# Two modulation products of the first chunk placed after its key scores, and one spill copy placed after the first scores

## The chip, the cores and the metric

One core of one Trainium2 chip runs the whole program. The metric is the device time of one execution in microseconds. A core has five engines that run side by side and wait for each other by semaphores: TensorE (PE; PEld is its weight load), VectorE (DVE), ScalarE (ACT), GpSimd (POOL) and SyncE (SP). SP and POOL issue the transfers, which 16 DMA engines carry out.

## The reference

One decoder layer for 512 prompt positions and 8 sample rows. The part that matters here, cut to its core:

```python
mod = jax.nn.silu(c) @ lp['w_mod'] + lp['b_mod']
sh1, sc1, gt1, sh2, sc2, gt2 = jnp.split(mod, 6, axis=-1)
...
x1 = x + gt1[:, None, :] * (merged @ lp['w_out'])
h2 = modulate(rmsnorm(x1, lp['g_norm2']), sh2, sc2)
x2 = x1 + gt2[:, None, :] * peer(h2, lp['w_pq'], lp['sub_keys'], lp['u_tab'], lp['v_tab'])
...
# peer: queries, scores of 2 x 128 keys per head, best 16 pairs, 128 experts per token
q = (hf @ w_pq).reshape(n, PEER_HEADS, 2, PEER_DHALF)
s = jnp.einsum('nhsd,hskd->nhsk', q, sub_keys)
...
u = jnp.take(u_tab, ec, axis=0)      # rows of 1024 floats, gathered by expert
act = gelu(einsum('cd,ced->ce', hc, u))
vr = jnp.take(v_tab, ec, axis=0)
out = einsum('ce,ced->cd', gc * act, vr)
```

The last sixth of `mod`, `gt2`, is the gain on the result of the experts; it is used only when a finished tile of 128 tokens is written out.

## The kernel before

The tokens go through the dense layers in two chunks: chunk 0 has 256 tokens, chunk 1 has 256 and the 8 samples. The experts of a tile of 128 tokens are then gathered row by row: 520 gathers from `u_tab` and 520 from `v_tab`, each of 128 rows of 4 KB, issued by POOL. VectorE forms a dot product for each u gather (L1930), TensorE sums the v rows (L1133). Nine places hold u rows and eight hold v rows, so POOL can only run ahead of these two by that much.

All dense work is written as one list of *products* (`NO`), each a group of matmuls that ends in one of five banks of PSUM, `acc0` to `acc4`, taken in turn. A product may take a bank only when the product five places earlier has been read out. Every engine walks this one list in order and does its share of each product. Until product `("first", 0)`, the key scores of the very first head, the list runs by itself. From there on (`PEER_FROM`) it is laced with the gathers: time is cut into *quarters*, in each of which POOL issues two u gathers and one to four v gathers, and the list `LIMITS` says up to which product the dense work may go in each quarter. The limits share out the products by an assumed cost (4.0 for a modulation product, 0.5 for its transposes, 3.6 for a block of weights).

The weights come as *pieces* of mostly 128 x 1024 floats into a ring of slots, issued by SP in the order in which the products use them (`load`, L599). Before `PEER_FROM` there are eleven slots; afterwards five, since the v rows need the others. A piece is issued when the last product that used its slot is through. SP takes its transfers strictly in order.

The vector `mod` is made by twelve products `("mod", i)`, each of which needs four pieces at once and ends on ScalarE, which copies it to `mrow[i]` (L1171); a product `("modT", i)` then transposes it (L811) and VectorE adds the bias (L1547). The table `MODS` says where in the list they stand. Products 10 and 11 make `gt2`.

The stretch of the change, in chunk 0: the eight `out` products give `x1`; the sum of its squares is made on TensorE (L823) and its root on ScalarE (L1193, product `norm`); VectorE takes the reciprocal, scales and modulates (L1553, L1555, L1570) and so gives `h2T`, row block by row block, to the `pq` products (L780), which make the queries. ScalarE copies each query block out (L1383). TensorE also transposes `x1` into token rows (`rowsx` 0 to 3, L932), which ScalarE copies to one of three spill buffers (L1271), and SP stores from there (L619). A spill buffer can be filled again when its store has landed. The key scores of the first head (`first`, L942) use queries 0 and 1; ScalarE copies them (L1387), VectorE ranks them (L1950 and on), and the first gather follows.

Of the kernel before, what the change touches and what calls it, by code (L numbers as in the profile page):

```python
# [16 lines left out]
P = 128  # L17
# [50 lines left out]
CT = 2  # L68
# [9 lines left out]
for _name, _w in (("ident", P), ("ones", P), ("mask", 2 * P), ("iota", TOPK), ("gsel", NKV), ("turn", P), ("sel16", P),  # L78
# [18 lines left out]
NMODS = 6 * DC // 4  # L97
# [3 lines left out]
        "scores": [("mod", 8)], ("o", 0): [("modT", 8), ("mod", 9)], ("o", 1): [("modT", 9)],  # L101
        "norm": [("mod", 10), ("mod", 11)], "rows": [("modT", 10), ("modT", 11)]}


def _plan():
# [22 lines left out]
    def chunk(ch):  # L128
# [49 lines left out]
        product(ch, "norm", 1, (), 3.5)  # L178
        mods(ch, "norm")
        for i in range(2 * (CT + ch)):  # L180
            product(ch, "rowsx", i, (), 1.0)
        mods(ch, "rows")
        for pair in range(PH // 2):
            for c in range(4 * pair, 4 * pair + 4):
                block(ch, "pq", c)
                if ch == 0 and c == 1:
                    product(0, "first", 0, (("keys", 0),), 0.5)
            for t in range(CT + ch):
                product(ch, "keys", (CT + ch) * pair + t, (("keys", pair),), 0.9)
            for i in range(0 if pair else 2 * (CT + ch)):  # L190
                product(ch, "rowsh", i, (), 1.0)
            if pair == 1:
                if ch:
                    product(ch, "spread", 0, (), 0.9)
                    product(ch, "spread", 1, (), 0.9)
                else:
                    product(1, "norm", 0, (), 3.5)
        for i in range(2):
            product(ch, "gt2", i, (), 0.9)
# [157 lines left out]
def peer_program(nc, X, Wd, O):  # L357
    ctx = ExitStack()
    with ctx:
# [54 lines left out]
        cond = area(A_COND, DC * 32, DC)  # L414
        mrow = [area(A_U + i * P, P) for i in range(NMODS)]
        xT = area(A_XC, CW, DC)
# [342 lines left out]
        def _(pe):  # L759
# [200 lines left out]
            def chunk(ch):  # L960
# [96 lines left out]
                else:  # L1057
                    pe.wait_ge(s_sq, ch * 2 * DC + 2 * DC)
                    square_sum(ch, 1, squares2)
                yield from modulations(ch, "norm")  # L1060
                yield from token_rows(ch, "rowsx", x1)
                yield from modulations(ch, "rows")
                for pair in range(PH // 2):
# [9 lines left out]
                    if pair == 1:  # L1073
# [8 lines left out]
                        else:  # L1082
                            yield NO[1, "norm", 0]
                            first_norm(1)
                for h in range(2):
                    yield NO[ch, "gt2", h]
# [65 lines left out]
        def _(act):  # L1152
# [120 lines left out]
            def chunk(ch):  # L1273
# [100 lines left out]
                root(ch, 1)  # L1374
                yield from modulations(ch, "norm")
                for i in range(2 * (CT + ch)):
                    yield NO[ch, "rowsx", i]
                    spill_rows(ch, "rowsx", i, rows_of(i // 2))
                for pair in range(PH // 2):
                    for c in range(4 * pair, 4 * pair + 4):  # L1380
# [3 lines left out]
                        if ch == 0 and c == 1:  # L1384
                            yield NO[0, "first", 0]
                            a = take(0, "first", 0)
                            release(act.copy(stage[0], a[:, 0:2 * NKEYS]), 0, "first", 0)  # L1387
                    for t in range(CT + ch):
                        m = (CT + ch) * pair + t
                        yield NO[ch, "keys", m]  # L1390
                        spill_rows(ch, "keys", m, rows_of(t))
# [6 lines left out]
                    if pair == 1:  # L1398
# [5 lines left out]
                        else:  # L1404
                            first_norm_squares(1)
                            yield NO[1, "norm", 0]
                            root(1, 0)

            def dense():
# [101 lines left out]
        def _(dve):  # L1511
# [266 lines left out]
            def chunk(ch):  # L1778
# [107 lines left out]
                modulate(ch, 3 * DC, h2T, h2T)  # L1886
                yield from modulations(ch, "rows")
                if ch == 0:
                    yield NO[1, "norm", 0]
                    scale_rows(1, 0, xT, xT, rstd)  # L1890
                for h in range(2):
                    yield NO[ch, "gt2", h]
# [385 lines left out]
```

## Time and profile before

| | us |
|---|---|
| median of 3 runs | 2034.86 |
| the three runs | 2034.47, 2040.5, 2034.86 |
| span of the profiled execution, first to last instruction | 2031.9 |
| busy in the span: PE, DVE, POOL, ACT | 1347.4, 1282.3, 1158.4, 555.6 |
| bytes moved in the span | 701.81 MB |
| first gather issued at | 382.82 |

The profiled execution has no time of its own beside its span; 2031.9 lies 3.0 below the median of the runs, and this is taken for what lies before the first and after the last instruction.

How to read the rows further down. In the chain of waits and in a timeline a row begins with the start and the length in us; a timeline names the engine, the line, output and input and how many instructions were merged, and in brackets how long the engine stood idle before and what it waited for. `x16` of an fp32 matmul are eight matmuls of two passes. In a table by stretches a row has the stretch and its length, then for PE, PEld, DVE, ACT and POOL the busy time and, in brackets, the instructions, and at the end the granted TensorE clock as a share of full speed, the busy share of the 16 DMA engines, and GB/s.

### The profile page before, as it was taken

What the parts mean: (1) busy time and instruction counts of PE and PEld (TensorE: products, weight loads), DVE (VectorE), ACT (ScalarE), POOL (GpSimd) and SP (SyncE); (2) the same over time, 40 slices, a digit from 0 to 9 for tenths busy, and PEclk for the clock granted to TensorE, in tenths of its full rate; (3) what the DMA queues carried; (4) which work ended last, traced back from release to release, by engine and by line L of the source; (5) the groups of instructions that cost most, each with busy time, mean ns of one, the idle gap of its engine ahead of it and who ended that gap; (6) DMA issues with size and microseconds to landing.
All of it is one profiled execution on the core that took longest, in us unless ns stands there. A gap on an engine that the chain in (4) does not pass through costs nothing.

```text
span 2031.9 us, 23255 instructions
## 1 busy us (share of the span) xinstructions
PE 1347.4 (66%) x7318; PEld 869.4 (43%) x7318; DVE 1282.3 (63%) x3168; ACT 555.6 (27%) x1518; POOL 1158.4 (57%) x1062
## 2 busy tenths in 40 slices
PE   6998999748786787898877684443444444534344
PEld 5886899636554555666655452110111111101111
DVE  3365345577888888667767656566667656655640
ACT  2446423132354245122213222112112112211110
POOL 0100100356665565667666767777777777777774
PEclk9999999979889888889989887556566567655667
DMA  9755345799999888999999999999999999999997
GB/s 367 263 169 200 114 158 196 265 348 372 407 366 400 331 325 312 398 378 395 409 406 409 409 404 378 379 387 390 380 389 374 389 377 383 358 377 368 382 403 298
DMA packets 202440, 701.81 MB, mean 345 GB/s; under 512 B 22568, under 2 KB 32368, under 8 KB 202032
## 3 DMA queue, kind: packets, MB, share of 16 engines
q0 software_dynamic: 149760, 545.33, 69.5%
q1 hardware_dynamic: 52560, 155.02, 21.0%
q8 instruction: 59, 0.97, 0.2%
q14 instruction: 61, 0.50, 0.1%
HBM read 691.26 MB, written 11.06 MB: 346 GB/s over the span
## 4 chain that ended last, share of the span: by engine, by line
PE 25%; issue 20%; POOL 18%; DMA 17%; DVE 16%; ACT 3%; POOLq 1%; SPq 0%; DVEq 0%; ACTq 0%
POOL arena L2091 18%; DMA arena<-in_v_tab,pku 13%; PE acc L780 9%; PE y L1133 5%; DVE arena L1930 5%; DMA arena<-in_u_tab,pku 2%; PE acc L838 2%; PE acc L792 2%; PE acc L793 2%; PE acc L794 2%; ACT arena L1227 1%; DVE arena L1666 1%; PE acc L807 1%; DMA arena<-w_mod 1%; PE acc L854 1%
## 5 line engine op out<-in xcount | busy, mean ns | idle before, releaser
L1930 DVE CUSTOM_DVE_ANT_0 arena<-arena 128x1024 f32<-128x1024 f32 x520 | 627.3, 1223 | 368.2 <-DMA arena<-in_u_tab,pku 361.2
L2091 POOL DMA_INDIRECT arena<-in_u_tab,pku x520 | 579.4, 1114 | 349.1 <-issue 155.6
L1133 PE MATMUL y<-arena 128*32 128x512 f32 x2080 | 412.9, 907 | 539.3 <-DMA arena<-in_v_tab,pku 538.4
L2091 POOL DMA_INDIRECT arena<-in_v_tab,pku x520 | 564.0, 1085 | 269.5 <-issue 153.4
L780 PE MATMUL acc<-arena 128*128 128x264 f32 (+1 forms) x2304 | 544.3, 394 | 16.7 <-ACT arena L1243 7.6
L780 PEld LDWEIGHTS acc<-arena 128*128 128x128 f32 x2304 | 443.1, 195 | 120.7 <-issue 48.5
L1133 PEld LDWEIGHTS y<-arena 128*32 128x32 f32 x2080 | 82.1, 143 | 772.3 <-issue 770.3
L1465 ACT CAST pku<-turned 128x8 uint32<-128x8 f32 x64 | 10.3, 160 | 368.5 <-PE turned L1117 368.5
L1447 ACT ACTIVATE pk<-pk 128x1 f32<-128x1 f32 x520 | 103.6, 281 | 2.1
L1116 PE MATMUL turned<-arena 128*128 128x256 f32 x128 | 59.4, 556 | 63.1 <-DVE arena L2006 63.0
L2134 POOL TENSOR_TENSOR o_lo<-arena,o_hi 128x256 fp32r<-128x256 f32 x8 | 6.6, 859 | 156.7 <-ACT o_hi L1346 156.7
L1444 ACT ACT_TABLE_LOAD x37 | 47.5, 1283 | 155.9 <-issue 104.0
L1116 PEld LDWEIGHTS turned<-arena 128*128 128x128 f32 x128 | 26.6, 252 | 132.1 <-DVE arena L2006 68.7
L1444 ACT ACTIVATE pk<-pk 128x8 f32<-128x8 f32 x65 | 13.6, 209 | 203.0 <-DVE pk L1930 189.9
L1252 ACT ACTIVATE arena<-acc 128x256 f32<-128x256 f32 (+1 forms) x32 | 12.4, 386 | 151.1 <-PE acc L780 88.9
L838 PE MATMUL acc<-arena 128*128 128x256 f32 (+1 forms) x208 | 49.5, 396 | 5.6 <-DVE arena L1635 5.6
L1578 DVE SCALAR_TENSOR_TENSOR arena<-arena,par 128x256 f32<-128x256 f32 x60 | 29.1, 485 | 34.0 <-ACT arena L1286 32.6
L1746 DVE TENSOR_TENSOR w_lo<-arena,w_hi 128x1024 fp32r<-128x1024 f32 x32 | 39.1, 1228 | 14.4 <-ACT w_hi L1186 13.2
L1738 DVE SCALAR_TENSOR_TENSOR arena<-arena,acc 128x256 f32<-128x256 f32 (+1 forms) x16 | 6.8, 425 | 64.8 <-PE acc L780 64.8
L838 PEld LDWEIGHTS acc<-arena 128*128 128x128 f32 x208 | 39.7, 194 | 15.7 <-issue 9.8
L2124 POOL MEMSET arena<- 128x1536 f32 x2 | 2.8, 1387 | 75.5 <-DVEq L1789 75.5
L1950 DVE MAX8 pk<-arena 128x8 f32<-128x128 f32 x132 | 38.7, 294 | 11.0 <-ACT arena L1387 7.6
(246 smaller groups left out, 1823.4 us busy)
## 6 DMA issues: line engine op xcount, KB each, us to landing
arena<-w_mod SPq DMA_DIRECT2D x48, 512.0 KB, 5.4
arena<-w_pq SPq DMA_DIRECT2D x32, 512.0 KB, 7.0
arena<-w_xr SPq DMA_DIRECT2D x20, 512.0 KB, 7.6
arena<-w_qk SPq DMA_DIRECT2D x20, 512.0 KB, 7.1
arena<-w_gr SPq DMA_DIRECT2D x20, 512.0 KB, 7.4
arena<-w_rnn SPq DMA_DIRECT2D x16, 640.0 KB, 4.1
arena<-in_u_tab,pku POOLq DMA_INDIRECT x520, 7.8
arena<-in_v_tab,pku POOLq DMA_INDIRECT x520, 6.9
```

What stands on the lines that cost most here:

```text
L780: mm = pe.matmul(a[:, 0:n], w[:, k, :], rhs[:, k, 0:n], start=(k == 0), stop=(k == ks - 1))
L792: pe.matmul(a[:, 0:CP], w1[:, k, :], hi[:, k, :], start=(k == 0), stop=False)
L793: pe.matmul(a[:, 0:CP], w1[:, k, :], lo[:, k, :], start=False, stop=False)
L794: mm = pe.matmul(a[:, 0:CP], w2[:, k, :], hi[:, k, :], start=False, stop=(k == DC - 1))
L838: mm = pe.matmul(a[:, 0:n], w[:, gate, i, :], xc[:, k, 0:n], start=(i == 0), stop=(i == len(BAND[j]) - 1))
L1116: pe.matmul(turned[:, 0:SLOT * 32], apart[n % 2][:, P:2 * P], to_rows, start=True, stop=True)
L1133: mm = pe.matmul(y[rows, h, :], spread[g % NTURN][:, 32 * j:32 * j + 32], rows_v[j][:, h * 512:(h + 1) * 512], start=first and (g != SAMPL ...
L1444: act.activation(gl, dots[g % 2], ACT.Gelu).then_inc(s_gl, 1)
L1447: ins = act.activation(wcol[at][:, j:j + 1], gl[:, j:j + 1], ACT.Copy, scale=gains[:, j:j + 1])
L1746: dve.tensor_tensor(w_lo[PIECE_SLOT[p]], ring[PIECE_SLOT[p]][:, 0:D].rearrange("p (k n) -> p k n", k=DC), w_hi[n % NHI].bitcast(F32), ALU. ...
L1930: dve.tensor_tensor_reduce(u_row[place], u_row[place], h_of[o], 1.0, 0.0, ALU.mult, ALU.add, dots[g % 2][:, j:j + 1]).then_inc(s_urd, 1)
L2091: pool.indirect_dma_start(out=row, out_offset=None, in_=table, in_offset=bass.IndirectOffsetOnAxis(ap=idx, axis=0), **more).then_inc(signa ...
```

## The change

The modulation products 10 and 11 and their transposes leave their places around `rowsx` and go to a new place, `"gains"`, behind the last key scores of chunk 0, ahead of the products `gt2` that need them. Their eight pieces of weights move with them, past the sixteen `pq` pieces. Two of the row buffers `mrow` move to another part of memory. On ScalarE the copy of the last `rowsx` product (number 3) is done behind the copy of the first scores; on TensorE that product stays where it is.

```diff
-        "norm": [("mod", 10), ("mod", 11)], "rows": [("modT", 10), ("modT", 11)]}
+        "gains": [("mod", 10), ("mod", 11), ("modT", 10), ("modT", 11)]}
...
         product(ch, "norm", 1, (), 3.5)
-        mods(ch, "norm")
         for i in range(2 * (CT + ch)):
             product(ch, "rowsx", i, (), 1.0)
-        mods(ch, "rows")
         for pair in range(PH // 2):
             for c in range(4 * pair, 4 * pair + 4):
                 block(ch, "pq", c)
...
                     product(1, "norm", 0, (), 3.5)
+        mods(ch, "gains")
         for i in range(2):
             product(ch, "gt2", i, (), 0.9)
...
-        mrow = [area(A_U + i * P, P) for i in range(NMODS)]
+        mrow = [area(A_U + i * P, P) for i in range(NMODS - 2)] + [area(A_Y + 256 + i * P, P) for i in range(2)]
...
-                yield from modulations(ch, "norm")
-                for i in range(2 * (CT + ch)):
+                late = [] if ch else [2 * CT - 1]
+                for i in range(2 * (CT + ch) - len(late)):
                     yield NO[ch, "rowsx", i]
                     spill_rows(ch, "rowsx", i, rows_of(i // 2))
                 for pair in range(PH // 2):
...
                             release(act.copy(stage[0], a[:, 0:2 * NKEYS]), 0, "first", 0)
+                            for i in late:
+                                spill_rows(0, "rowsx", i)
```

The same calls of `modulations` move in the programs of TensorE, ScalarE and VectorE.

What it does to the order, at three places. TensorE between the last sum of squares and the first key scores; in the kernel before, L807 are the modulation products, L932 the `rowsx` transposes, L811 the transposes of the modulation, L780 the queries 0 and 1, L942 the first scores:

```order
L823 MATMUL turned<-arena,const 128x256 x2
L807 MATMUL acc<-arena 32x128 x64
L932 MATMUL acc<-const,arena 128x128 x16
L811 MATMUL acc<-const,arena 128x128 x2
L780 MATMUL acc<-arena 128x256 x16
L942 MATMUL acc<-arena 128x128 x2
```

In the changed kernel the same operations stand one line number lower:

```order
L822 MATMUL turned<-arena,const 128x256 x2
L931 MATMUL acc<-const,arena 128x128 x16
L779 MATMUL acc<-arena 128x256 x16
L941 MATMUL acc<-arena 128x128 x2
```

The 64 and the 2 matmuls of the modulation are gone from here; nothing stands between the transposes and the queries.

TensorE at the end of chunk 0's part of the list, before: L956 are the last key scores, L1133 sums of v rows, L1095 the `gt2` products, L1116 and L1117 turn the indices of the next v gathers, and L780 is now the first block of chunk 1.

```order
L956 MATMUL acc<-arena 128x128 x8
L1133 MATMUL y<-arena 32x512 x8
L1095 MATMUL acc<-const,mod 128x128 x8
L1116 MATMUL turned<-arena 128x256
L1117 MATMUL turned<-arena 128x8
L780 MATMUL acc<-arena 128x264 x24
```

And in the changed kernel, where L955 are the last key scores, L1131 the sums, L1114 and L1115 the turning and L1093 `gt2`:

```order
L955 MATMUL acc<-arena 128x128 x8
L1131 MATMUL y<-arena 32x512 x8
L806 MATMUL acc<-arena 32x128 x32
L1114 MATMUL turned<-arena 128x256
L1115 MATMUL turned<-arena 128x8
L806 MATMUL acc<-arena 32x128 x32
L810 MATMUL acc<-const,arena 128x128 x2
L1093 MATMUL acc<-const,mod 128x128 x8
L779 MATMUL acc<-arena 128x264 x8
```

The two modulation products (L806) now stand in two quarters, between the sums and `gt2`.

SP's transfers at the same place, before (L599 loads weights, L619 stores key scores, L699 fetches them for the ranking):

```order
L599 DMA arena<-w_pq 128x1024 x4
L619 DMA key_rows<-arena 128x512
L699 DMA arena<-key_rows 128x256
L619 DMA key_rows<-arena 128x512
L599 DMA arena<-w_keys 128x512
L599 DMA arena<-w_xr 128x1024 x4
L619 DMA key_rows<-arena 128x512 x2
L599 DMA arena<-w_xr 128x1024 x4
```

And in the changed kernel, with all of these line numbers one lower:

```order
L598 DMA arena<-w_pq 128x1024 x4
L618 DMA key_rows<-arena 128x512 x2
L598 DMA arena<-w_keys 128x512
L698 DMA arena<-key_rows 128x256
L598 DMA arena<-w_mod 128x1024 x4
L618 DMA key_rows<-arena 128x512 x2
L598 DMA arena<-w_mod 128x1024 x4
L598 DMA arena<-w_xr 128x1024 x6
```

Eight loads of `w_mod` come in ahead of those of chunk 1's first weights (`w_xr`). By the slots, the fourth piece of product 10 waits for the last `pq` product, the first piece of product 11 for the last key scores, the other three for product 10, and of `w_xr` the first waits for product 10 and the next four for product 11.

## Rows read from the trace of the kernel before

**Rows 1.** The page's slices (40 equal ones): DMA busy share in tenths, GB/s.

```profile
DMA  9755345799999888999999999999999999999997
GB/s 367 263 169 200 114 158 196 265 348 372 407 366 400 331 325 312 398 378 395 409 406 409 409 404 378 379 387 390 380 389 374 389 377 383 358 377 368 382 403 298
```

**Rows 2.** Chain of waits, from the last sum of squares to the first ranking.

```profile
356.22 3.63 PE acc L807 x128
...
361.09 8.60 DMA x_rows<-arena
369.76 0.59 ACT arena L1271
...
370.77 0.70 PE acc L942 x4
371.49 0.38 ACT arena L1387
371.89 0.31 DVE pk L1950
```

**Rows 3.** Timeline of PE over the same stretch.

```profile
356.15 3.70 PE L807 MATMUL acc<-arena 128*32 128x128 f32 x128
359.79 1.97 PE L932 MATMUL acc<-const,arena 128*128 128x128 f32 x16
361.59 0.38 PE L811 MATMUL acc<-const,arena 128*128 128x128 f32 x2
362.00 7.14 PE L780 MATMUL acc<-arena 128*128 128x256 f32 x32
```

**Rows 4.** Timeline of ACT over the same stretch.

```profile
356.26 0.47 ACT L1193 ACTIVATE arena<-turned,par 128x256 f32<-128x256 f32 x1 [0.85 <-PE turned L823]
...
370.25 0.65 ACT L1383 COPY arena<-acc 128x256 f32<-128x256 f32 x2
```

**Rows 5.** Timeline of DVE over the same stretch.

```profile
356.84 1.75 DVE L1553 RECIPROCAL arena<-arena 128x256 f32<-128x256 f32 x1 [2.00 <-ACT arena L1193]
358.63 2.77 DVE L1555 TENSOR_TENSOR arena<-arena 128x256 f32<-128x256 f32 x8
361.44 2.67 DVE L1570 TENSOR_SCALAR arena<-arena,mod 128x256 f32<-128x256 f32 x8
```

**Rows 6.** Timeline of PE later on: the same sums after a short and a longer idle.

```profile
1215.98 1.92 PE L1133 MATMUL y<-arena 128*32 128x512 f32 x16 [1.42 <-DMA arena<-in_v_tab,pku]
...
1225.88 3.64 PE L1133 MATMUL y<-arena 128*32 128x512 f32 x16 [3.56 <-DMA arena<-in_v_tab,pku]
```

**Rows 7.** DMA issues from 320 to 356 us: count, KB each, median us to landing.

```profile
arena<-w_mod SPq DMA_DIRECT2D x8, 512.0 KB, 3.8
```

**Rows 8.** Table by stretches, while most of the eight pieces are loaded now.

```profile
320.00:340.00 20.00, 20.00 (x167) 19.89 (x167) 14.18 (x23) 10.06 (x13) 0.00 (x0) 1.00 0.67 226
```

**Rows 9.** Table by stretches of 10 us, around the new place.

```profile
460.00:470.00 10.00, 10.00 (x62) 7.56 (x61) 9.82 (x19) 1.88 (x6) 6.24 (x5) 1.00 0.73 237
...
490.00:500.00 10.00, 8.11 (x45) 4.86 (x46) 6.87 (x18) 2.12 (x5) 6.01 (x7) 0.80 1.03 409
...
560.00:570.00 10.00, 10.00 (x49) 4.96 (x42) 7.26 (x23) 2.90 (x12) 3.74 (x4) 0.89 0.74 285
570.00:580.00 10.00, 10.00 (x53) 7.11 (x53) 9.79 (x24) 7.11 (x16) 8.48 (x6) 1.00 0.91 319
```

**Rows 10.** Timeline of PE around the new place.

```profile
482.83 2.02 PE L956 MATMUL acc<-arena 128*128 128x128 f32 x16 [0.66 <-ACT arena L1383]
490.42 3.63 PE L1133 MATMUL y<-arena 128*32 128x512 f32 x16 [5.57 <-DMA arena<-in_v_tab,pku]
493.98 2.05 PE L1095 MATMUL acc<-const,mod 128*128 128x128 f32 x16
...
498.06 10.92 PE L780 MATMUL acc<-arena 128*128 128x264 f32 x48 [1.47 <-DVE arena L1570]
```

**Rows 11.** Landing times of the weight loads (L599) from 440 to 570 us.

```profile
DMA to landing us min/median/max: 3.2/6.8/8.5
```

More of the change, by code:

```diff
@@ L1059, in chunk @@
                     square_sum(ch, 1, squares2)
-                yield from modulations(ch, "norm")
                 yield from token_rows(ch, "rowsx", x1)
-                yield from modulations(ch, "rows")
                 for pair in range(PH // 2):
@@ L1084, in chunk @@
                             first_norm(1)
+                yield from modulations(ch, "gains")
                 for h in range(2):
@@ L1374, in chunk @@
                 root(ch, 1)
-                yield from modulations(ch, "norm")
-                for i in range(2 * (CT + ch)):
+                late = [] if ch else [2 * CT - 1]
+                for i in range(2 * (CT + ch) - len(late)):
                     yield NO[ch, "rowsx", i]
@@ L1407, in chunk @@
                             root(1, 0)
+                yield from modulations(ch, "gains")
             def dense():
@@ L1886, in chunk @@
                 modulate(ch, 3 * DC, h2T, h2T)
-                yield from modulations(ch, "rows")
                 if ch == 0:
@@ L1890, in chunk @@
                     scale_rows(1, 0, xT, xT, rstd)
+                yield from modulations(ch, "gains")
                 for h in range(2):
```

## Prediction

> **What bounds the kernel now.** I read the page's slices first. The gathers begin in the eighth slice (382.82 us). From the ninth on the DMA engines are nine tenths busy or more in all slices but the last and three near 700 us, mostly at 350 to 410 GB/s; from the second to the eighth they have room [rows 1]. So the program is two programs: a dense part of some 380 us in which the transfers are mostly covered, and a gather part of 1650 us that goes at the pace of the DMA engines. A microsecond saved ahead of the first gather is a microsecond saved, if it is on the path to that gather; a megabyte moved behind it is paid for.
>
> Next comes the chain of waits over the stretch of the change [rows 2]. It goes through the two modulation products (3.63 us), the `rowsx` copies, the store of a spill buffer (8.60) for which the copy of `rowsx` 3 waits, that copy (0.59), the first scores and their copy, and reaches VectorE's ranking at 371.89. Added up, the pieces that the change takes off this chain are 3.63 + 8.60 + 0.59 = 12.8 us. But a chain shows only the wait that ended last, so the last step was to read the engines' timelines, to see how far behind the second chain ends.
>
> **Ahead of the first gather.** The second chain starts from the same sum of squares: ScalarE's root at 356.26 for 0.47, VectorE's reciprocal 1.75, eight scalings 2.77, eight modulations 2.67 from 361.44 on [rows 4, 5]. None of these waits for the modulation products. TensorE starts the queries at 362.00, when the modulation's own transposes (0.38) end; the first block of `h2T` is there at about 361.44 + 2.67/8 = 361.8. So without the products the queries can start 0.2 us earlier, no more. They take 7.14 us for 32 passes, 0.22 each, as much as any passes here, so TensorE and not VectorE sets their pace: they end at 369.14 now [rows 3], and at about 368.95 after. The copy that waited for the spill is through at 369.76 + 0.59 = 370.35, only 1.2 us later [rows 2]. After the change ScalarE copies query 1 as soon as it is made (half of 0.65, to about 369.3); the step from that copy to the ranking stays as it is, 371.89 - (370.25 + 0.65) = 1.0 us by the timeline, up to 1.26 by the chain's own ends [rows 2, 4]. The ranking starts at about 370.5 instead of 371.89: a gain of 1.3 us out of the 12.8. The 3.70 + 0.38 us of products and transposes on TensorE go from a place where they lay beside VectorE's 7.2 us of normalising, at no cost.
>
> The other price is TensorE's clock. With the products gone TensorE has nothing to do from 356.22 + 1.97 = 358.2 until 361.8, 3.6 us. Later in this trace the same sixteen passes take 1.92 us after an idle of 1.42 and 3.64 after an idle of 3.56 [rows 6], the ratio of the levels 2.4 and 1.2 GHz. If that happens to the queries they lose the 1.7 us that these rows differ by; bounds are 0 and 7.14 (both products wholly at the low level). The idle is as long as the one in the row, so I take 1.7. Sum ahead of the gathers: -1.3 + 1.7 = +0.4 us, with ends at -1.3 and +5.8.
>
> The late copy costs nothing: ScalarE has its 0.59 us free while VectorE ranks. SP's store of `rowsx` 3 waits for it, and the loads of `pq` 4 and 5, now issued behind that store, go out near 371 instead of 358; landing takes at most 8.5 us [rows 11], so they are there by about 380, while TensorE still has queries 2 and 3 (another 7.14, the same work as [rows 3]), eight key scores and four row transposes to do. The edit to `mrow` moves a buffer and costs nothing.
>
> **Behind the last key scores.** The eight pieces are 8 x 512 KB = 4.19 MB [rows 7]. Now all eight are issued between 320 and 356 us [rows 7], where TensorE is busy without a break and the DMA engines are at 0.67 [rows 8]: they cost nothing there. In the changed kernel they go out when chunk 0's last queries are through, near 480 to 500 us, where the stretch 490 to 500 runs at a DMA share of 1.03 and 409 GB/s, as the whole of the stage does nearly everywhere [rows 9]. No transfer leaves the stage in exchange, since the five slots hold the same `pq` pieces ahead of the first gather in both kernels. At 410 GB/s the pieces take 4.19 / 0.410 = 10.2 us from the gathers. The lower bound is that they fill the dips: 460 to 470 at 0.73, 560 to 570 at 0.74, 570 to 580 at 0.91, together (0.30 + 0.29 + 0.12) x 10 = 7.1 us below 1.03 [rows 9], which would leave 3.1. The first dip is nearly over when the first slot comes free, and the other two are work of chunk 1, which the pieces delay, so that the dips move along with it; so I take the full 10.2.
>
> The Trainium skill ("DMA: Bandwidth & Descriptors", Specifications) gives a limit of about 358 GB/s from HBM for one core. By it the eight pieces would take 11.7 us, an estimate from that page; the stretch at 409 GB/s of gathers and weights, all from HBM, does not bear it out, and the sum goes by the row.
>
> The wait that comes with it: product 10 needs a piece whose slot the last `pq` product frees. TensorE ends the key scores at 484.85 and stands idle for 5.57 us for v rows until 490.42 anyway [rows 10], which covers a landing of 6.8 [rows 11] from just ahead of the scores' start at 482.83. Product 11 is worse off: three of its pieces go out only when product 10 is through, at about 494 + 1.9 = 496 (half of 3.70), and land by 503 to 504.5 [rows 3, 11]. Then follow product 11 (1.85), a copy, the transposes, `gt2` (2.05), and chunk 1's first block starts near 510 to 512 instead of 498.06 [rows 10]. Behind TensorE's wait in its queue stand the sums of v rows; VectorE, whose share of `gt2` and whose modulation of chunk 1's rows (L1570) come next in its list, stops too, with the dot products of the u rows behind. Meanwhile POOL fills the places that are free and the eight pieces and `w_xr` use the DMA engines, so this wait and the 10.2 us are mostly the same time. If the gathers run dry, one landing comes on top, up to 8.5. I add nothing for it and keep 18.7 as the upper end.
>
> Sum: span 2031.9 + 0.4 + 10.2 = 2042.5; with the 3.0 us by which the runs' median stands above the span, **2045.5 us**, 0.5% slower.
>
> **The rivals.**
> *The loads fill the dips.* 3.1 us instead of 10.2, and the clock does or doesn't fall: 2034.9 + 3.1 + (-1.3 or 0.4) = 2036.7 to 2038.4, inside 0.3%. For it: the DMA engines are not full everywhere in the stage, and the slices 14 to 16 (660 to 813 us) show eight tenths [rows 1]. Against: each dip is a wait of another engine, and delayed work delays the dip with it.
> *The gathers run dry.* TensorE and VectorE stop for product 11 long enough that nine u places and eight v places are all full: 2034.9 + 0.4 + 18.7 = 2054. It decides when POOL, between product 10 and chunk 1's first block, waits over 2 us for VectorE or TensorE.
> *Faster, by the chain of waits.* If the queries could start when the transposes end at 358.2 the full 12.8 us would come off, and with the loads hidden the time would be 2022. That needs `h2T` before 358.2, while VectorE begins its modulations at 361.44 [rows 5]; the point from which it decides is a DVE chain 3.6 us shorter than shown.
> *Nothing moves*: the 1.3 us and the loads cancel or hide, 2033.5 to 2035.
>
> **How the numbers follow.** The forecast has 0.48, the filled dips 0.24, the dry gathers 0.16, nothing moves 0.05, faster 0.07. A measurement of this kernel can tell about 0.3%, 6.1 us: faster is under 2028.8, slower over 2041. Faster gets 0.07; same gets the dips and the nothing, 0.29; slower the rest, 0.64. The range leaves out the faster rival and the tail behind the dry gathers, and reaches from 2034.5, where the filled dips meet no change, to the upper end of 2054.
>
> **What the profile would show.** Right: the first gather between 381 and 385 us, neither 12 us earlier nor later; queries 0 and 1 from 361.8 on with no spill wait on ScalarE; a granted clock under 1.00 in that stretch; loads of `w_mod` near 480 to 500; chunk 1's first block 10 us later or more; and the same GB/s as before from there on, so that the delay stays to the end. Wrong: the first gather before 379 us; or chunk 1's delay made up by 800 us, which would say that the DMA engines had room; or POOL idle for long near 500 us, which points to the dry gathers.

## The result, and the profile after

| | before | after |
|---|---|---|
| median of 10 runs each, side by side | 2036.55 us | 2048.32 us |
| ratio, 95% interval | | 1.0044 [1.0023, 1.0065] |
| span of the profiled execution | 2031.9 us | 2043.6 us |
| first gather | 382.82 us | 383.64 us |
| chunk 1's first block | 498.06 us | 518.05 us |

The change makes the kernel slower by 0.44%, 9.0 us (4.7 to 13.2). A second timing on another occasion, among the experiments below, gave 1.0073 [1.0043, 1.0104].

The profile of the changed kernel, in the order in which that of before was read. First the page's slices, DMA busy share and GB/s, beside [rows 1]:

```profile
DMA  9755354699999989899999999999999999999997
GB/s 367 269 164 194 114 164 132 246 348 386 408 365 391 365 304 336 334 409 405 409 406 410 408 403 387 382 379 392 388 396 376 370 373 381 338 400 386 371 391 291
```

The program is cut in two as before: room up to the eighth slice, nearly full DMA engines behind it. The seventh slice (307 to 358 us) fell from 196 to 132 GB/s, since the eight pieces are no longer loaded there. Loading less there buys nothing that can be seen: ScalarE's root, which ends that part, starts at 356.04, 358.33 and 356.48 us in the three profiles of the changed kernel, at 356.26 and 356.43 in the two of before.

Ahead of the first gather, TensorE's timeline and then ScalarE's, beside [rows 3] and [rows 4]:

```profile
355.84 1.91 PE L931 MATMUL acc<-const,arena 128*128 128x128 f32 x16
361.78 9.53 PE L779 MATMUL acc<-arena 128*128 128x256 f32 x32 [4.03 <-DVE arena L1571]
371.14 0.38 PE L941 MATMUL acc<-arena 128*128 128x128 f32 x2
```

```profile
356.04 0.47 ACT L1191 ACTIVATE arena<-turned,par 128x256 f32<-128x256 f32 x1 [0.85 <-PE turned L822]
356.48 1.56 ACT L1269 COPY arena<-acc 128x512 f32<-128x512 f32 x3
367.89 0.37 ACT L1381 COPY arena<-acc 128x256 f32<-128x256 f32 x1 [9.85 <-PE acc L779]
371.35 0.37 ACT L1381 COPY arena<-acc 128x256 f32<-128x256 f32 x1 [3.08 <-PE acc L779]
372.30 0.37 ACT L1385 COPY arena<-acc 128x256 f32<-128x256 f32 x1 [0.58 <-PE acc L941]
372.56 0.59 ACT L1269 COPY arena<-acc 128x512 f32<-128x512 f32 x1
```

The products and the wait for the spill are gone, and still the queries begin at 361.78, as before: what releases them is VectorE's modulation (L1571). They now follow an idle of 4.03 us and take 9.53 instead of 7.14. The table by stretches (columns as in [rows 9]; the last three are granted clock, DMA share, GB/s) splits them in two:

```profile
361.78:366.50 4.72, 4.72 (x11) 3.82 (x12) 2.11 (x7) 0.00 (x0) 0.00 (x0) 0.50 0.43 165
367.00:371.31 4.31, 4.31 (x22) 3.79 (x21) 0.00 (x0) 0.37 (x1) 0.00 (x0) 1.00 0.00 0
```

The first 4.72 us ran at the lower of the two levels, the rest at full clock; half of 4.72 is 2.36, about the loss of 2.39. The reader can measure this stretch from ScalarE's root, which starts both: root to first gather is 383.64 - 356.04 = 27.60 us, before it was 382.82 - 356.26 = 26.56.

Behind the last key scores, TensorE's timeline beside [rows 10]:

```profile
490.57 3.64 PE L1131 MATMUL y<-arena 128*32 128x512 f32 x16 [7.47 <-DMA arena<-in_v_tab,pku]
493.96 3.09 PE L806 MATMUL acc<-arena 128*32 128x128 f32 x64
...
509.25 3.64 PE L806 MATMUL acc<-arena 128*32 128x128 f32 x64 [11.45 <-DMA arena<-w_mod]
512.83 0.84 PE L810 MATMUL acc<-const,arena 128*128 128x128 f32 x2
513.59 2.05 PE L1093 MATMUL acc<-const,mod 128*128 128x128 f32 x16
518.05 3.80 PE L779 MATMUL acc<-arena 128*128 128x264 f32 x16 [2.41 <-DVE arena L1571]
```

The landing times of the weight loads (L598) from 440 to 570 us, which answers to [rows 11]:

```profile
DMA to landing us min/median/max: 5.0/7.0/14.6
```

The longest of them, 14.6, is a load of `w_xr` issued between 512.9 and 514.3, behind the eight pieces. The last two pieces of product 11, and the clock while it ran:

```profile
L598 SPq DMA_DIRECT2D arena<-w_mod x2: 430/430/431, 497.5 to 498.0; - x2
DMA to landing us min/median/max: 11.0/11.0/11.0
```

```profile
509.25:512.89 3.64, 3.64 (x65) 3.26 (x65) 0.00 (x0) 0.00 (x0) 0.45 (x1) 0.50 1.03 412
```

Product 11 waits 11.45 us for its pieces. VectorE stands behind it in the list, and POOL behind VectorE and TensorE; their timelines:

```profile
513.34 0.20 DVE L1548 TENSOR_TENSOR mod<-acc,par 128x36 f32<-128x36 f32 x1 [14.45 <-PE acc L810]
```

```profile
508.76 0.94 POOL L2092 DMA_INDIRECT arena<-in_u_tab,pku  x1 [0.30 <-issue]
524.57 0.94 POOL L2092 DMA_INDIRECT arena<-in_v_tab,pku  x1 [14.87 <-PE y L1131]
```

POOL issues nothing for 14.87 us. The table by stretches says whether the DMA engines starved:

```profile
356.00:366.00 10.00, 5.97 (x27) 4.96 (x25) 7.20 (x17) 2.00 (x4) 0.00 (x0) 0.69 0.73 244
490.00:500.00 10.00, 7.23 (x84) 4.40 (x84) 6.30 (x12) 2.39 (x6) 5.93 (x6) 0.67 1.03 414
500.00:510.00 10.00, 0.75 (x16) 0.78 (x20) 0.00 (x0) 0.00 (x0) 7.53 (x8) 0.50 1.03 411
510.00:520.00 10.00, 7.53 (x83) 6.35 (x76) 6.28 (x19) 3.35 (x11) 0.00 (x0) 0.83 1.03 408
520.00:530.00 10.00, 10.00 (x54) 7.12 (x53) 6.54 (x15) 2.35 (x6) 4.21 (x5) 1.00 1.03 407
```

They did not: from 490 to 530 the share is 1.03 throughout, with POOL at 0.00 in one of the stretches. What had been issued, gathers up to 508.76 and the pieces, kept the queues fed. That the wait cost no transfer time here is what this table shows; that the bytes did is for the experiments.

### The profile page after: what moved, and what is told of

Read it like the earlier page. It is cut to its first block, busy times and chain, and to the rows that moved or that the text cites. A ratio compares the mean times of both kernels' runs of the same rounds, so it can differ in the third digit from the quotient of the medians.

```text
span 2043.6 us, 23252 instructions
## 1 busy us (share of the span) xinstructions
PE 1351.4 (66%) x7318; PEld 872.4 (43%) x7318; DVE 1281.6 (63%) x3168; ACT 553.5 (27%) x1517; POOL 1160.1 (57%) x1062
## 4 chain that ended last, share of the span: by engine, by line
DMA 16%; POOL 15%; issue 14%; PE 11%; DVE 7%; ACT 2%; POOLq 0%; SPq 0%; ACTq 0%; DVEq 0%
POOL arena L2092 15%; DMA arena<-in_v_tab,pku 14%; PE y L1131 6%; PE acc L779 4%; DVE arena L1931 2%; DMA arena<-in_u_tab,pku 1%; DMA arena<-in_xT 1%; PE acc L919 0%; DVE arena L1667 0%; DVE pku L1952 0%; ACT arena L1225 0%; POOLq L2088 0%; PE turned L1114 0%; DVE pk L1951 0%; DVE pku L1964 0%
## 5 line engine op out<-in xcount | busy, mean ns | idle before, releaser
L1131 PE MATMUL y<-arena 128*32 128x512 f32 x2080 | 416.9, 914 | 527.6 <-DMA arena<-in_v_tab,pku 527.5
L779 PEld LDWEIGHTS acc<-arena 128*128 128x128 f32 x2304 | 443.7, 195 | 127.2 <-issue 56.0
L1131 PEld LDWEIGHTS y<-arena 128*32 128x32 f32 x2080 | 82.8, 143 | 758.6 <-issue 756.7
L1114 PE MATMUL turned<-arena 128*128 128x256 f32 x128 | 58.2, 545 | 60.2 <-DVE arena L2007 55.7
L1114 PEld LDWEIGHTS turned<-arena 128*128 128x128 f32 x128 | 26.3, 248 | 128.0 <-issue 67.5
L806 PE MATMUL acc<-arena 128*32 128x128 f32 x768 | 29.4, 317 | 28.5 <-DMA arena<-w_mod 28.5
L1747 DVE TENSOR_TENSOR w_lo<-arena,w_hi 128x1024 fp32r<-128x1024 f32 x32 | 39.1, 1228 | 14.4 <-ACT w_hi L1184 13.2
L1225 ACT ACTIVATE arena<-arena,stat 128x256 f32<-128x256 f32 x64 | 31.7, 496 | 52.5 <-DVE stat L1673 52.5
```

The lines of the kernel that those rows point to most:

```text
L779: mm = pe.matmul(a[:, 0:n], w[:, k, :], rhs[:, k, 0:n], start=(k == 0), stop=(k == ks - 1))
L806: mm = pe.matmul(a[32 * q:32 * q + 32, 0:P], cond[:, k, :], ws[q][:, k, :], start=(k == 0), stop=(k == DC - 1))
L1114: pe.matmul(turned[:, 0:SLOT * 32], apart[n % 2][:, P:2 * P], to_rows, start=True, stop=True)
L1131: mm = pe.matmul(y[rows, h, :], spread[g % NTURN][:, 32 * j:32 * j + 32], rows_v[j][:, h * 512:(h + 1) * 512], start=first and (g != SAMPL ...
L1225: act.activation(probs[i % 2][:, j, :], probs[i % 2][:, j, :], ACT.Exp, bias=st[:, j:j + 1], accum_out=st[:, G + j:G + j + 1])
L1747: dve.tensor_tensor(w_lo[PIECE_SLOT[p]], ring[PIECE_SLOT[p]][:, 0:D].rearrange("p (k n) -> p k n", k=DC), w_hi[n % NHI].bitcast(F32), ALU. ...
```

## The experiments

For the loss behind the key scores there were two theories. **Bytes**: 4.19 MB more go through DMA engines that are full. **Waits**: the place of the products, with the wait of 11.45 us and all that stands behind it. Ahead of the first gather the question was whether TensorE's idle, by its clock, makes the queries longer. Delays below are those of the issue of the k-th gather (both tables counted together) against the first profile of before, each from one profiled execution, in us:

```
    k   before | before_again   after  after_again  after_timed  small_loads  small_again  bytes_only  front_only  trans_only  filled    spread
    0    382.8 |     -0.5       +0.8       +3.3        +1.9         +0.7        -0.3         -1.7        -1.4        +0.5      -1.4      +1.4
   60    494.4 |     -2.2       +0.8       +3.6        +2.1         +1.6        +0.9         -2.1        -4.4        -0.3      +0.7      +3.0
   68    508.7 |     +0.5       -1.2       +1.8        -0.8         -1.8        -2.7         +2.4        -1.5        +1.8      -0.2      +4.5
   72    516.8 |     +0.5      +10.7      +13.4       +11.7         +1.4        +2.2         +2.4        -3.6        -0.4     +10.9      +8.0
   80    534.2 |     +0.6       +6.7       +9.3        +7.7         -2.6        -1.8         +2.5        -6.6        -3.4      +6.8      +4.0
  120    604.6 |     -0.6       +5.5       +8.0        +6.4         -3.9        -3.1         +7.6        -3.3        +0.1      +5.6      +2.7
  150    661.2 |     +0.0       +2.7       +5.4        +3.7         -6.7        -5.8         +6.9        -6.9        -3.2      +2.9      -0.0
  300    933.0 |     +1.7       +9.8      +15.0       +15.3         +2.3        +4.9         +6.2       -10.4        -6.9     +13.8      +5.6
  600   1402.6 |     +0.4       +8.5      +11.1       +11.0         +0.5        +3.3         +3.3       -11.1        -7.3      +9.8      +6.3
 1038   2012.1 |     +4.4      +12.2      +15.2        +9.5         +6.6        +8.6        +10.6        +1.7        +1.0     +14.2      +9.3
```

**front_only.** The products 10 and 11 go back to where they were; their transposes follow the first scores; the late copy stays.

```diff
-        "gains": [("mod", 10), ("mod", 11), ("modT", 10), ("modT", 11)]}
+        "norm": [("mod", 10), ("mod", 11)], "early": [("modT", 10), ("modT", 11)]}
...
```

> The products 10 and 11 go back to their old place ahead of rowsx, only their transposes stand behind the first scores, and the late copy stays; no loads move. Theory (second chain 1.2 us behind, no idle on TensorE, so no fall of its clock): queries 0 and 1 take 7.14 us again, the ranking starts 1.0 to 1.4 us earlier than in the kernel before, the first gather goes out at 381.4 to 381.9, and the whole is 1.3 us shorter, a ratio of 0.999 to 1.000. Rival, the chain of waits taken at its word (8.60 + 0.59 us of spill wait removed): first gather near 374, ratio 0.995 to 0.996.

Measured: 2032.69 us, ratio 0.9969 [0.9948, 0.9991]. The queries:

```profile
361.98 7.14 PE L780 MATMUL acc<-arena 128*128 128x256 f32 x32 [0.25 <-DVE arena L1573]
```

The root starts at 356.24 and the first gather at 381.45: from root to first gather 25.21, or 1.35 less than before, the predicted 1.3 of the chain. The whole run gains 6.3 us (1.8 to 10.6), more than the 1.3; trans_only below takes that up.

**small_loads and small_again.** The changed kernel with 64 of 1024 columns of each of the eight pieces loaded; the other columns of a slot keep what was loaded there before. The second is the same kernel on the occasion of bytes_only.

```diff
+                if name == "mod" and i >= 40:
+                    sp.dma_start(ring[s][:, 0:64], src[:, 0:64]).then_inc(s_w[s], 16)
+                    return
```

> The changed kernel, but of each of the eight moved pieces only 64 of 1024 columns are loaded (so the products 10 and 11 use weights left in the slot, and the gain gt2 is not the reference's). Order, slots and waits are unchanged. Theory (bytes): the loads cost a sixteenth, 0.6 us, and with 0.8 us ahead of the gathers the time is 1 to 2 us above the kernel before, ratio 1.000 to 1.002, although TensorE still waits several us for product 11. Rival (the waits for product 11 cost the time): product 11 still waits for loads that go out only after product 10, so the time stays 6 to 10 us above, ratio 1.003 to 1.005.

> The changed kernel with 64 of the 1024 columns of each of the eight pieces loaded, as before in small_loads, for a second interval beside that of bytes_only: the place of the products and the wait for each piece stay, 15/16 of the bytes go. If the bytes are the price, 1.000 to 1.002 (what the later queries cost); if the waits are, 1.003 to 1.005.

Measured: 2044.0 us, 1.0023 [0.9997, 1.0049], and 2040.63 us, 1.0008 [0.9987, 1.003]. TensorE in the trace of small_loads, and POOL's wait:

```profile
499.93 3.64 PE L809 MATMUL acc<-arena 128*32 128x128 f32 x64 [7.88 <-DMA arena<-w_mod]
...
508.76 3.58 PE L782 MATMUL acc<-arena 128*128 128x264 f32 x15 [2.43 <-DVE arena L1574]
```

```profile
515.27 0.94 POOL L2095 DMA_INDIRECT arena<-in_v_tab,pku  x1 [6.27 <-PE y L1134]
```

Product 11 still waits 7.88 us and chunk 1 still begins 10.7 late, yet the step at the 72nd gather is gone: +1.4 instead of +10.7. From there to the 150th gather the changed kernel stays 9.3 to 9.4 us behind this one (6.7 against -2.6, 5.5 against -3.9, 2.7 against -6.7), and 8.5 us behind small_again. The bytes left out are 15/16 of 4.19 MB, at 410 GB/s 9.6 us. But the step is itself a wait of POOL, and this wait fell too, from 14.87 us to 6.27 and in small_again to 7.96: without the bytes the pieces land sooner. So these two runs do not keep the waits at the length that they have in the changed kernel, and the traces alone do not tell bytes from waits.

**bytes_only.** The other half: the kernel before with its products where they were, and eight extra loads that nobody reads. They go into the places of `xin` and `gfin`, whose own two loads of 512 KB each are issued at 559.68 and 555.66 us instead of 394.74 and 385.53.

```diff
-                if k == 4:
+                if 14 <= k < 30 and k % 2 == 0:
+                    j = (k - 14) // 2
+                    if j >= 2:
+                        sp.wait_ge(s_extra[j % 2], 16 * (j // 2))
+                    sp.dma_start((xin, gfin)[j % 2], Wd["mod"][20 + j // 2][:, j % 2 * D:(j % 2 + 1) * D]).then_inc(s_extra[j % 2], 16)
+                if k == 30:
+                    for e in range(2):
+                        sp.wait_ge(s_extra[e], 16 * 4)
                     sp.dma_start(gfin, X["gfin"]).then_inc(s_gfin, 16)
...
-                if k == 8:
+                if k == 31:
                     load_xin(0)
```

> The kernel before with both modulation products where they were, and eight extra loads of 512 KB of the same weights, read by nobody, one in every second quarter from the 32nd gather to the 85th, into the places of xin and of the final gain (whose own loads come behind them). TensorE waits for none of them. If the bytes themselves are the price, 4.19 MB at 410 GB/s = 10.2 us come on top: ratio 1.005, at least 1.003, and the delay against the kernel before grows step by step by 1.3 us a load between the 32nd and the 85th gather. If the price was TensorE's waits for the pieces, nothing comes on top: ratio 0.999 to 1.001, no lasting delay behind the 90th gather.

Measured: 2044.63 us, 1.0041 [1.0016, 1.0065], or 8.4 us (3.3 to 13.2). SP's first and last extra load, and TensorE at chunk 1's first block:

```profile
444.28 0.43 SPq L736 DMA_DIRECT2D arena<-w_mod  x1
...
538.74 0.43 SPq L736 DMA_DIRECT2D arena<-w_mod  x1
```

```profile
500.48 10.92 PE L788 MATMUL acc<-arena 128*128 128x264 f32 x48 [1.47 <-DVE arena L1578]
```

No wait for a piece, chunk 1 only 2.4 later, and the bytes are paid for all the same: from -1.7 at the first gather the delay comes to +6.9 at the 150th, 8.6 us, though not in the even steps that were expected. Of these, 4.2 us are there by the 80th gather, and the rest comes between the 100th (+2.7) and the 120th, behind the last extra load and the two loads that were put off. The interval of the whole run, which holds those two loads in either kernel, excludes the 0.999 to 1.001 of the waits.

**after_timed.** The changed kernel on the same occasion.

> The changed kernel, unaltered, on the same chip and beside the same runs of the kernel before as bytes_only and small_again: 1.0044 again, between 1.003 and 1.006. If bytes and waits add up, its loss is the sum of theirs within 0.2%.

Measured: 2051.04 us, 1.0073 [1.0043, 1.0104], above what was expected. The parts, 0.41% for bytes_only and 0.08% for small_again, add to 0.49%, 0.24% short of it; with intervals of 0.2 to 0.3% to either side that neither shows nor excludes a part that belongs to both together. The runs of this occasion can also be set against each other directly, by their means. The changed kernel takes 10.4 us (4.7 to 16.0) more than small_again, from which it differs only in the bytes, with the longer wait that they bring. It takes 7.4 us (1.7 to 13.2) more than bytes_only, of which about 1 us lies ahead of the first gather: the bytes alone are not the whole loss. bytes_only and small_again are 3.0 us apart (-0.7 to 6.6) and cannot be told from each other.

**spread.** The same bytes, but product 10 stands behind the third pair of key scores, and so no two sets of pieces are waited for in a row.

```diff
-        "gains": [("mod", 10), ("mod", 11), ("modT", 10), ("modT", 11)]}
+        "half": [("mod", 10)], "gains": [("mod", 11), ("modT", 10), ("modT", 11)]}
...
```

> The changed kernel with product 10 behind the third pair's key scores and product 11 behind the fourth's, so that no piece of product 11 has to wait for product 10; the same 4.19 MB in the same stage. Theory (bytes): the gathers lose the same time, spread over 450 to 520 us, and at the hundredth gather and after the delay is 8 to 11 us; ratio 1.003 to 1.006. Rival (the 11.45 us wait of TensorE for product 11 and the 14.87 us of POOL behind it cost the time): the waits go and the ratio falls to 1.000 to 1.002.

Measured: 2044.43 us, 1.0025 [1.0, 1.0051], between the two and therefore inconclusive. The delay expected at the hundredth gather, 8 to 11 us, is not there: it is +2.0, but in the changed kernel it is no more than +4.7 at that place. In TensorE's timeline the wait has moved, and not gone, and POOL's wait is less than half as long:

```profile
471.83 9.59 PE L781 MATMUL acc<-arena 128*128 128x256 f32 x32 [4.61 <-DMA arena<-w_pq]
...
512.99 3.45 PE L781 MATMUL acc<-arena 128*128 128x264 f32 x7 [5.47 <-DMA arena<-w_xr]
```

```profile
521.86 0.94 POOL L2098 DMA_INDIRECT arena<-in_v_tab,pku  x1 [6.30 <-PE y L1135]
```

Set against no_late_copy, below, which was timed beside it and has the products where the changed kernel has them, spread is 6.3 us faster by the means (1.6 to 10.9), with the same bytes. So the place in the stage counts too. Two things differ: POOL's wait, and the dips, since from 560 to 600 us spread runs at 409, 403, 379 and 406 GB/s, which is 15.97 MB, and the changed kernel moves 14.13. They were not tried apart.

**twice.** The changed kernel with both products done a second time, from pieces loaded a second time.

```diff
-        "gains": [("mod", 10), ("mod", 11), ("modT", 10), ("modT", 11)]}
+        "gains": [("mod", 10), ("mod", 11), ("again", 10), ("again", 11), ("modT", 10), ("modT", 11)]}
...
```

> The changed kernel with both products done twice in the new place, from pieces that are loaded twice: eight more loads, 4.19 MB more, four products in a row. Theory (bytes): another 4.19 MB at 410 GB/s, 10.2 us above the changed kernel, about 20 us above the kernel before, ratio 1.008 to 1.012. Rival (waits): two more waits of TensorE like the 11.45 us for product 11, each with the product and the restart of the sums behind it, 25 us or more above the changed kernel, ratio over 1.016.

Measured: 2081.96 us, 1.0224 [1.0191, 1.0257], 34.2 us (29.7 to 38.8) by the means over filled, which is the changed kernel but for eight matmuls and was timed beside it. The bytes ask for 10.2. The stretches of its trace:

```profile
510.00:520.00 10.00, 0.00 (x0) 0.00 (x0) 3.70 (x6) 2.93 (x10) 0.00 (x0) 0.62 1.03 410
520.00:530.00 10.00, 3.64 (x64) 3.21 (x64) 0.00 (x0) 0.27 (x1) 0.00 (x0) 0.67 1.02 408
530.00:540.00 10.00, 5.03 (x76) 4.00 (x80) 0.00 (x0) 0.27 (x1) 0.00 (x0) 0.52 0.43 166
```

and POOL's timeline there:

```profile
541.78 0.94 POOL L2094 DMA_INDIRECT arena<-in_v_tab,pku  x1 [32.12 <-PE y L1133]
```

With three more waits in a row POOL stands still for 32.12 us, and now the DMA engines do run dry, at 0.43. So POOL's wait leaves the DMA engines busy only as long as what was issued before lasts; the changed kernel, with POOL idle for 14.87, is on the safe side of that point.

**filled.** The changed kernel with eight useless matmuls behind the `rowsx` transposes.

```diff
+                if ch == 0:
+                    for k in range(DC):
+                        pe.matmul(y[:, 0, 0:CP], ones, squares2[:, k, 0:CP], start=True, stop=True, skip_group_check=True)
```

> The changed kernel with eight matmuls (16 passes, 3.6 us) of no use put on TensorE between the rowsx transposes and the queries, where it stood idle for 4.03 us. Theory (clock): the queries take 7.1 to 7.4 us instead of 9.53 at a granted clock of 1.00, the ranking and the first gather come 2.0 to 2.4 us earlier than in the changed kernel, near 381.4, and the rest is unchanged. Rival (the 9.53 us come from something else, VectorE's pace or the weights' landing): the queries still take over 9 us and the first gather stays near 383.6.

Measured: 2047.68 us, 1.005 [1.0025, 1.0074]. TensorE's timeline:

```profile
357.76 3.62 PE L1062 MATMUL y<-arena,const 128*128 128x256 f32 x16
361.95 7.14 PE L779 MATMUL acc<-arena 128*128 128x256 f32 x32 [0.57 <-DVE arena L1574]
```

and the stretch in which the changed kernel has a granted clock of 0.69:

```profile
356.00:366.00 10.00, 9.43 (x52) 8.21 (x51) 7.20 (x17) 2.32 (x5) 0.00 (x0) 1.00 0.75 247
```

More work on TensorE, the clock stays at 1.00, and the queries are back at 7.14; the first gather comes at 381.44, root to gather 25.22. That settles the clock. The whole run shows nothing of it: at the 60th gather this kernel is already level with the first profile of the changed one (+0.7 and +0.8), and from the 72nd to the 200th it stays within 0.2 us of it.

**no_late_copy.** The changed kernel with the copy of `rowsx` 3 in its old place.

```diff
-                late = [] if ch else [2 * CT - 1]
+                late = []
```

> The changed kernel with ScalarE's copy of rowsx 3 back at its old place, ahead of the copies of queries 0 and 1; the products stay behind the key scores. Theory: with the queries at 9.5 us the spill wait is over before the second query ends, so the ranking and the first gather come within 0.3 us of the changed kernel's (first gather 383.3 to 384.0) and the time is the same, ratio to the kernel before 1.003 to 1.006. Rival (the late copy is worth its 8.60 us of store): first gather 5 us later or more.

Measured: 2049.44 us, 1.0053 [1.003, 1.0075]. ScalarE waits for the spill again, but is through at 365.3, long before query 1:

```profile
364.72 0.58 ACT L1269 COPY arena<-acc 128x512 f32<-128x512 f32 x1 [5.78 <-DMA x_rows<-arena]
368.82 0.37 ACT L1381 COPY arena<-acc 128x256 f32<-128x256 f32 x1 [3.52 <-PE acc L779]
```

Root (356.94) to first gather (384.57) is 27.63, against 27.60 with the late copy: with the products gone, the late copy is worth nothing.

**trans_only.** front_only without the late copy, so that against before only the two transposes have moved, with the buffers that they read.

```diff
-        "norm": [("mod", 10), ("mod", 11)], "rows": [("modT", 10), ("modT", 11)]}
+        "norm": [("mod", 10), ("mod", 11)], "early": [("modT", 10), ("modT", 11)]}
...
-        mods(ch, "rows")
...
                     product(0, "first", 0, (("keys", 0),), 0.5)
+                    mods(0, "early")
...
```

> The kernel front_only without the late copy: products 10 and 11 at their old place, only their transposes behind the first scores. It tells what of front_only's gain (ratio 0.9969) the late copy made. If the gain is the 1.4 us of the first gather and what follows from it: first gather at 382.8 as in the kernel before, ratio 0.999 to 1.001. Rival (the moved transposes, or the quarters shared out anew, make the gain): ratio 0.996 to 0.998 with the first gather still at 382.8.

Measured: 2031.89 us, 0.9965 [0.994, 0.9989]. The copy waits for the spill again, 8.03 us, and the first gather is 0.5 later than before; the whole run is as fast as front_only. This is what the rival of the expectation said. So the gain of these two kernels, some 7 us, comes behind the first gather. The transposes now stand in the part of the list that is shared out over the quarters, and 20 of the 140 limits change by that. Whether this is the cause was not tried. The changed kernel has the same thing on a larger scale: worked out from its list, 82 of the 140 limits let the dense work go up to another product than before. small_loads, small_again and spread have these limits or nearly the same, bytes_only has those of before; so what they cost or give is in the loss of the first three and not in that of bytes_only. front_only and trans_only are the versions that beat both kernels.

**after_again and before_again.** Both kernels unaltered, profiled a second time.

> The changed kernel once more, unaltered, for a second trace: how far do two executions of one program differ? If the delay against the kernel before is set between 500 and 560 us, the gathers up to number 60 lie within 1 us of the first trace and the jump of about 10 us at the seventieth is there again; from there on the two may drift apart by several us.

> The kernel before, unaltered, profiled a second time, to see how far two executions of one program drift apart. If the step between the gathers near the 70th belongs to the change and not to chance, the k-th gather here stays within 2 us of the first profile of before up to the 100th and has no step of 10 us there; later a drift of 3 to 5 us is expected, as the two profiles of the changed kernel show between them. Should a step of 8 us or more appear at the 70th gather here too, the reading of the bytes falls.

Measured: spans 2046.8 and 2036.4 us. In all three profiles of the changed kernel the delay jumps by 11.6 to 12.5 us from the 68th to the 72nd gather, in neither of before. Two profiles of one program otherwise differ by at most 3.0 us up to the 200th gather and drift apart by up to 11 us behind it, and a delay at the end is to be read with that in mind.

## Why the prediction came out as it did

**Sign and size.** Predicted were 10.6 us over the median then known; measured 9.0 (4.7 to 13.2), in the second timing 14.9 (8.8 to 21.2). The spans differ by 11.7. That the sum came so near is in part luck. The prediction gave nothing to the moving of the two transposes and the sharing out anew of the quarters, and trans_only shows an effect of some 7 us for a part of that, nearly as large as the forecast. The 3.0 us put between span and time were a little too much: each run that lists both has 1.9 to 2.8.

**The chain's 12.8 us.** Right: a second chain lay 1.2 us behind. With the queries at their old length (front_only, filled) the stretch from root to first gather shrinks by 1.35 and 1.34 us, against 1.3 worked out from [rows 2 to 5].

**The clock.** Right in mechanism, too small in size. The queries lost 2.39 us instead of the 1.7 taken over from [rows 6]; the granted clock from 356 to 366 is 0.69. The sum ahead of the gathers became +1.04 instead of +0.4. The mis-sized term is the loss carried over from sixteen passes to thirty-two: the sixteen of [rows 6] lasted 3.64 us at the low level, with a granted clock of 0.50 from their start to their end, and could lose no more than half of that; the queries stayed at that level for 4.72 us before the clock rose, and lost half of 4.72. The stretch of those sixteen in the trace of before:

```profile
1225.88:1229.52 3.64, 3.63 (x17) 0.72 (x17) 2.56 (x9) 0.00 (x0) 2.92 (x3) 0.50 1.02 406
```

One sentence does not hold in this case besides: a microsecond ahead of the first gather was taken for a microsecond saved, but the trace of filled starts its gathers 2.2 us earlier than the first of the changed kernel and by the 60th gather has nothing left of it.

**The eight pieces.** Right in size, as far as the runs tell: 10.2 us were put down for the bytes; bytes_only shows 8.4 (3.3 to 13.2) in the time of the whole run and 8.6 in the trace, and loading 15/16 less in the new place takes off 10.4 (4.7 to 16.0), with the shorter wait in it. They went out from 468.0 to 498.0 us, where 480 to 500 was forecast. The rival of the filled dips (3.1 us) falls for the changed kernel. The stretch from 460 to 470 rose only from 237 [rows 9] to 291 GB/s, which is (291 - 237) x 10 us = 0.54 MB of the 4.19, or 1.3 us of the 10.2. The two dips of chunk 1, in [rows 9] from 560 to 580, moved along as forecast; behind them before had

```profile
580.00:590.00 10.00, 3.64 (x17) 2.77 (x15) 8.85 (x28) 8.58 (x19) 7.56 (x9) 0.80 1.02 406
590.00:600.00 10.00, 9.24 (x38) 5.46 (x39) 9.55 (x24) 0.60 (x3) 5.50 (x6) 0.68 1.03 408
```

and the changed kernel has

```profile
560.00:570.00 10.00, 3.57 (x16) 1.77 (x20) 7.12 (x16) 3.78 (x13) 5.17 (x6) 0.56 1.02 402
570.00:580.00 10.00, 10.00 (x47) 7.52 (x40) 8.84 (x23) 3.31 (x10) 5.22 (x6) 0.93 0.93 322
580.00:590.00 10.00, 10.00 (x54) 5.79 (x53) 9.32 (x24) 2.09 (x11) 5.49 (x5) 1.00 0.86 307
590.00:600.00 10.00, 9.37 (x50) 6.36 (x48) 9.41 (x35) 4.66 (x10) 7.87 (x8) 1.00 0.98 382
```

Over these 40 us that is 14.18 MB before and 14.13 MB after: moved, not filled. In spread it is 15.97 MB, so there the rival is not dead.

The stretches at 407 to 414 GB/s from 490 to 530 us also agree with a sentence that the prediction lacked: the Trainium skill ("Perfetto Trace Analysis", Roofline) calls 358 GB/s the share of a core whose neighbour is active too, and says that one core alone can draw more.

**The wait for product 11.** Nothing was added for it, and the runs bear that out within their reach: with a wait of 7.9 us and without the bytes the ratio is 1.0023 and 1.0008, neither told from 1. No run has the whole 11.45 us without the bytes. Its size was wrong. Product 11 began at 509.25 and not at 503 to 504.5, chunk 1's first block at 518.05 instead of 510 to 512. Product 10 ended at 497.05 and not at 496; its successor's last piece was issued at 498.0 and needed 11.0 us, where 8.5, the longest landing of [rows 11], had been taken as the most that a load can need. And product 11 itself ran at a granted clock of 0.50, for 3.64 us instead of 1.85: the prediction had asked what an idle costs by the clock only ahead of the first gather.

**The point at which the dry gathers decide** was put wrongly. A POOL wait over 2 us was to mean that the gathers run dry; POOL waited 14.87 us and the DMA share stayed at 1.03. The rival's own price was not paid; in twice, with 32.12 us of POOL's idle, the share did fall. By this case POOL's wait is the wrong sign, and the DMA share of the stretch is the right one.

**What stays open.** How much of the loss, beyond the bytes, the new place takes, with its wait and its 82 changed limits together: by the two ratios without the bytes 4.7 and 1.6 us, each with room for nothing and for 10 and 6; by the step from bytes_only to the changed kernel 7.4 us (1.7 to 13.2), about 1 us of it ahead of the first gather. Why spread pays less for the same bytes, and why moving two transposes gains 7 us.

## What to carry to other kernels

A chain of waits names what ended last, not what can be won: read the timeline of each other engine over the stretch, and count only the lead over the second chain. Where the DMA engines are full, a transfer moved into the stage can cost up to its bytes over the measured rate, even if nobody waits for it, as bytes_only shows; spread shows that it also matters where in the stage it stands. Taking the same loads away from the stage with room gave nothing back that could be seen. Whether a waiting issuer starves its queues is read from the DMA share of the stretch, since what it issued before goes on landing.

## What the runs showed of the hardware

Thirty-two passes behind an idle of 4.02 to 4.03 us on TensorE took 9.53 (after), 9.56 (no_late_copy), 9.58 (twice), 9.71 (after_again), 9.76 (small_again), 9.88 (spread), 10.09 (small_loads) and 10.13 us (after_timed), behind an idle of 0.24 to 0.57 us 7.14 to 7.15. The same idle thus cost between 2.4 and 3.0 us, and work without any use in it (3.62 us of matmuls) gave all of it back.

With no gather issued from 509.7 to 524.57 us, the DMA engines still moved 408 GB/s; in twice, with more pieces on the way, they fell to 166 GB/s only in the stretch from 530 to 540 us, some 20 us after POOL's last issue at 508.72.
